# Weight slots in rows of h released two by two, one more slot over the distances, in a transformer layer in split fp32

### What is the reference?

```python
h = rmsnorm(x, g_mix)
u = h @ w_in                       # columns: fourier | q | k | v, 1024 each
y_f = fourier_mix(u_f) @ w_fourier_out
y_a = diff_attention(q, k, v, lam, slopes, g_subln, lambda_init) @ w_attn_out
gates = sigmoid(h @ w_branch_gate + b_branch_gate)
x = x + (gates[0] * y_f + gates[1] * y_a) @ w_o
h2 = rmsnorm(x, g_ffn)
x = x + (silu(h2 @ w_ffn_gate) * (h2 @ w_ffn_up)) @ w_ffn_down      # d_ff = 2816
h3 = rmsnorm(x, g_ple)
x = x + sigmoid(h3 @ w_ple_gate) * (p @ w_ple_proj)
return rmsnorm(x, g_final)
```

### Which lines change?

A third slot, over the distance table (176 KB), joins those that are released by the end of the scores, and that release now also waits until the distances have been read for the last time (`biased`). The four slots over tiles 2 to 5 of `h_hi` are no longer released all by the end of V(3,3): tiles 2 and 3 are released by V(3,1), tiles 4 and 5 by V(3,2). The result `y` moves from 176 KB to 24 KB, which the silu buffers held. The tables HIGHS and LOWS are new throughout; a few of their lines are shown.

```diff
-SCORE_SLOTS = 2
+SCORE_SLOTS = 3
 WARMING = 18
-MORE_SLOTS = 6
+MORE_SLOTS = 7
...
 HIGHS = {
...
-    ("FG", 0, 0): (75, 76), ("x1T", 1): (78, 78),
+    ("FG", 0, 0): (77, 78), ("x1T", 1): (80, 80),
...
-    ("FG", 3, 0): (104, 108), ("FG", 3, 1): (111, 111), ("gT", 2): (111, 111),
+    ("FG", 3, 0): (107, 111), ("FG", 3, 1): (111, 111), ("gT", 2): (111, 113),
...
-    ("D", 4, 0): (135, 136), ("gT", 5): (139, 139), ("D", 5, 0): (139, 140), ("D", 5, 1): (140, 141),
+    ("D", 4, 0): (137, 139), ("gT", 5): (139, 139), ("D", 5, 0): (140, 142), ("D", 5, 1): (143, 143),
...
-        raw_at = [RAW + 4 * K * r for r in range(RAW_SLOTS)] + [n * K for n in (184, 200, 8, 12, 16, 20)]
+        raw_at = [RAW + 4 * K * r for r in range(RAW_SLOTS)] + [n * K for n in (184, 200, 176, 8, 12, 16, 20)]
...
-        y = place("y", 176 * K, [P, D])
+        y = place("y", 24 * K, [P, D])
...
                 if WIDER <= j < WIDER + SCORE_SLOTS:
 
                     sp.wait_ge(score_done, 2 * HEADS)
+                    sp.wait_ge(biased, 2 * HEADS)
                 elif WIDER <= j < WIDER + MORE_SLOTS:
 
-                    sp.wait_ge(chunk_done, USED["V", PAIRS - 1, 3])
+                    dead = (j - WIDER - SCORE_SLOTS) // 2
+                    sp.wait_ge(*product_done(("V", PAIRS - 1, 1 + dead)))
```

More of the change, by code:

```diff
@@ L232 @@
 HIGHS = {
-    "turned": (2, 2, 2, 2, 2, 2, 2, 2), "squares": (2, 4, 4, 4, 4, 4, 4, 4), "roots": (5, 6, 7, 8, 8),
[38 rows of a table removed]
+    "turned": (2, 2, 2, 2, 2, 2, 2, 2), "squares": (3, 4, 4, 4, 4, 4, 4, 4), "roots": (4, 5, 5, 6, 8),
[38 rows of a table added]
     ("PG", 2, 0): (148, 148)}
 LOWS = {
-    "turned": (2, 2, 2, 2, 2, 2, 2, 4), "folds": (4, 4, 5), "roots": (5, 5, 5, 7, 9), ("Q", 0, 0): (9, 10),
[6 rows of a table removed]
+    "turned": (2, 2, 2, 2, 2, 2, 2, 4), "folds": (4, 4, 4), "roots": (5, 5, 5, 7, 7), ("Q", 0, 0): (7, 7),
[6 rows of a table added]
     ("S", 1): (41, 41, 41, 41), ("T", 0, 1): (41, 41), ("G", 2, 1): (41, 41), ("K", 2, 0): (41, 41, 41),
[2 rows of a table removed]
[2 rows of a table added]
     ("PV", 1): (44, 44), ("OS", 1): (44, 44), ("K", 3, 1): (44, 44, 44), ("ON", 1): (44, 44),
[4 rows of a table removed]
[4 rows of a table added]
     ("PV", 3): (48, 48), ("OS", 3): (48, 48), ("K", 5, 1): (48, 48, 48), ("ON", 3): (48, 48),
     ("V", 2, 0): (48, 48), ("T", 4, 0): (48, 48), ("S", 5): (48, 48, 48, 48), ("T", 4, 1): (48, 48),
[25 rows of a table removed]
[25 rows of a table added]
     ("PG", 1, 0): (148, 148), ("PG", 1, 1): (148, 148), ("PG", 2, 0): (148, 148)}
```

### What did one profiled run look like?

One profiled execution on the slowest core, in us unless ns is written; L12 is line 12 of the kernel. 1 busy time (PEld: TensorE's weight loads), 2 busy tenths in 40 slices (PEclk: granted clock), 3 DMA queues, 4 the chain that ended last, 5 costly groups with the idle time before them and its releaser, 6 DMA issues.

```text
span 448.1 us, 6452 instructions; the slowest of 8 cores (439.0 to 448.1 us)
## 1 busy us (share of the span) xinstructions
PE 429.2 (96%) x2418; PEld 366.7 (82%) x2418; DVE 318.8 (71%) x434; ACT 259.1 (58%) x362; POOL 20.9 (5%) x48
## 2 busy tenths in 40 slices
PE   7799998999999999999999999998999999998893
PEld 5589886898678899988998799986778888887783
DVE  3647799989785564247452387378999988978894
ACT  4577467758745225133522354277689876877692
POOL 0005000010000000000000000020000000000021
PEclk9899999999999999999999999999999999999898
DMA  7999639998991010210103114579999999999941
GB/s 220 311 332 321 213 128 298 312 326 252 321 301 65 1 49 1 94 48 6 42 1 94 48 47 102 195 233 310 340 343 328 306 338 345 313 318 342 343 177 47
DMA packets 26669, 91.98 MB, mean 205 GB/s; under 512 B 3472, under 2 KB 4496, under 8 KB 26640
## 3 DMA queue, kind: packets, MB, share of 16 engines
q1 hardware_dynamic: 26640, 91.58, 63.0%
HBM read 91.04 MB, written 0.52 MB: 204 GB/s over the span
## 4 chain that ended last, share of the span: by engine, by line
PE 79%; DMA 9%; DVE 6%; ACT 2%; issue 1%; POOL 1%; SPq 0%; POOLq 0%; ACTq 0%; DVEq 0%
PE banks L1267 70%; DMA w_raw<-in_stream_dram 6%; PE banks L1464 3%; PE banks L1291 3%; DMA x_raw<-in_x_turned_dram 3%; PE banks L1436 2%; DVE w_lo L957 1%; DVE v L1031 1%; DVE k_scaled L1019 1%; DVE x_tile L975 1%; DVE probs L1157 1%; DVE folded_lo L957 1%; ACT w_hi L780 0%; POOL o_rstd L711 0%; DVE probs L1115 0%
## 5 line engine op out<-in xcount | busy, mean ns | idle before, releaser
L957 DVE TENSOR_TENSOR w_lo<-w_raw,w_hi 128x1024 fp32r<-128x1024 f32 (+2 forms) x150 | 174.0, 1203 | 11.5 <-ACT w_hi L780 10.0
L780 ACT CAST w_hi<-w_raw 128x1024 fp32r<-128x1024 f32 x146 | 148.4, 1050 | 34.1 <-DMA w_raw<-in_stream_dram 17.4
L1267 PE MATMUL banks<-w_hi,h_hi 128*128 128x256 f32 (+1 forms) x304 | 92.1, 303 | 0.5 <-DVE w_lo L957 0.5
L1267 PE MATMUL banks<-w_hi,h_lo 128*128 128x256 f32 (+1 forms) x304 | 91.3, 300 | 0.0
L1267 PE MATMUL banks<-w_lo,h_hi 128*128 128x256 f32 (+1 forms) x304 | 91.2, 300 | 0.0
L1267 PEld LDWEIGHTS banks<-w_hi,h_hi 128*128 128x128 f32 x304 | 58.1, 191 | 3.3 <-issue 1.0
L1267 PEld LDWEIGHTS banks<-w_hi,h_lo 128*128 128x128 f32 x304 | 58.1, 191 | 2.0
L1267 PEld LDWEIGHTS banks<-w_lo,h_hi 128*128 128x128 f32 x304 | 58.1, 191 | 1.9
L1267 PE MATMUL banks<-h_hi,w_hi 128*128 128x512 f32 x128 | 51.4, 402 | 3.6 <-DVE h_lo L970 2.6
L1267 PE MATMUL banks<-h_hi,w_lo 128*128 128x512 f32 x128 | 50.4, 394 | 0.0
L1267 PE MATMUL banks<-h_lo,w_hi 128*128 128x512 f32 x128 | 50.4, 394 | 0.0
(11 more groups left out here) (211 smaller groups left out, 674.1 us busy)
## 6 DMA issues: line engine op xcount, KB each, us to landing
w_raw<-in_stream_dram SPq DMA_DIRECT2D x148, 512.0 KB, 10.1
x_tile<-in_x_pairs_dram SPq DMA_DIRECT2D x8, 512.0 KB, 13.6
x_raw<-in_x_turned_dram SPq DMA_DIRECT2D x7, 512.0 KB, 14.1
x_first<-in_x_first_dram SPq DMA_DIRECT2D x1, 516.0 KB, 4.8
gain_mix<-in_g_mix_dram SPq DMA_DIRECT2D x1, 512.0 KB, 17.1
gate_f<-in_b_branch_gate_dram SPq DMA_DIRECT2D x1, 512.0 KB, 5.1
distance<-const_distance_dram SPq DMA_DIRECT2D x1, 512.0 KB, 5.2
gate_a<-in_b_branch_gate_dram SPq DMA_DIRECT2D x1, 512.0 KB, 10.4
```

Source lines behind the costliest of these rows:

```text
L780: nc.scalar.copy(w_hi_buf[HI_SLOT[i]][:], w_raw[SLOT[i]][:]).then_inc(w_hi, 1)
L957: return nc.vector.tensor_tensor(dst, src, hi.bitcast(F32), ALU.subtract)
L1267: ins = nc.tensor.matmul(out_ap, a, b, start=first and q == 0, stop=last and q == 2)
```

### How long did it take before?

| what | value |
|---|---|
| median of 3 runs | 447.76 us (446.71 to 463.15) |
| time of the profiled execution | 450.24 us |
| its span, slowest core (core 2) | 448.1 us (cores 439.0 to 448.1) |
| granted clock, core 2 / other cores | 0.988 / 0.992 to 0.997 |
| PE, DVE, ACT, POOL busy | 96%, 71%, 58%, 5% |
| read from HBM | 91.04 MB, 204 GB/s over the span |
| chain that ended last | PE 79%, DMA 9%, DVE 6%, ACT 2% |

### Faster or slower?

Faster: a run takes 0.92% less time than it did.

The changed kernel takes 444.38 us in the median against 448.42 us, 8 runs each. The ratio is 0.9908 with a 95% interval of [0.9888, 0.9928]: 4.1 us less. Disturbed runs of 461 us and more are among the 8 of either kernel, and every ratio in this document leaves such runs out. The profiled execution took 444.14 us, its slowest core (core 4) 441.9 us, and the cores 438.8 to 441.9 us where they took 439.0 to 448.1 us before. The profiled execution before, 450.24 us, lies 1.8 us above its kernel's median, so the 6.2 us between the two slowest cores are more than the change gives.

What follows compares the result with a forecast made beforehand. The weight stream was taken to bound the kernel from about 300 us, TensorE staying nearly full; 2.65 us idle plus 1.4 us clock, 4.0 us at most, counted as 3.2 us: 447.8 - 3.2 = 444.6 us, range 441.5 to 448.0 us.

Steps and rivals of the forecast that it cites:

- The stream bounds the last third, and the change fills the stop with five chunks: Weight stream, unpaused from about 300 us: 7.5 of 8 us lost at 286 to 294 us get filled by five chunks.
- the 7.3 us of five chunks: Stop before 294 us: five freed slots carry 7.3 us of traffic, 1.5 us per 0.524 MB chunk at 357 GB/s.
- Everything behind lands up to 7 us earlier: Weight transfers behind the stop at 286 to 294 us: all of them land up to 7 us earlier.
- TensorE takes back at most 2.65 us of idle and 1.4 us of clock, 4.0 us, and I count 3.2 us: TensorE, 412 to 416 us: 2.65 us idle; next 4 us at clock 0.65, worth 1.4 us; 3.2 us counted.
- the cap of 4.0 us: TensorE's idle and clock loss from 412 us: together 4.0 us at most to win back.
- the cut to 3.2 us: Total gain: 3.2 us counted of 4.0, as gT's split stays and another core may end last without this hole.
- The hole is at the last gT: At the last gT, TensorE idles 2.7 us: a copy awaiting a chunk stands ahead of the silu and gT's split.
- Risk: the new tables open a second hole: Splits placed before their chunk lands or before urgent softmax or gate: second hole of 2.65 + 1.4 us, about 451 us.
- Nothing changes earlier: Before the late stretch: no gain or loss was named there, and no engine gets added work.
- a discount for other cores: Total gain: taken as 3.2 instead of 4.0 us partly because another core may end last without this hole.
- The lead: Transfers behind the filled stop: how much sooner they land, up to 7 us.

### Why was the prediction right, and where it missed?

The main cause of the outcome is that the weight stream no longer stops for about 8 us before 294 us: the time without traffic fell from 7.9 to 1.1 us in the median of the cores, and TensorE no longer waits for late chunks some 115 us later. With the new slots and the old tables the kernel took 0.9907 of the time before, the whole of the 0.9908; with the new tables and the old slots it took 1.0006. The *stretch* below is the time from the start of the last PV to the start of the last run of 78 matmuls; all that earlier transfers can change lies in it, and it fell from 129.6 to 125.8 us in the median of the cores.

- *The stream bounds the last third, and the change fills the stop with five chunks.* Right. Four windows of 2 us with DMA shares of 0.22, 0.00, 0.00 and 0.02 have 1.00, 1.02, 1.02 and 0.99 after, and the 6.8 us gained in the median core are near the 7.3 us of five chunks. The loading queue stood for 12.4 us in one wait for TensorE before, and the DMA engines ran dry under it. The Trainium skill, "DMA: Bandwidth & Descriptors", section "Anatomy of one DMA — SWDGE (gpsimd) path", says that a semaphore wait happens on the issuing sequencer before dispatch, so that the DMA engines only consume their queues; the trace is in line with that. That the first waiting load held up others that were free to go is not shown: the loads behind the four needed slots that the same quarter of V, or a later step, frees.
- *Everything behind lands up to 7 us earlier.* Too large, the step that was mis-sized. On the slowest cores of the two profiles ScalarE began the 135th copy, the one ahead of gT 4's silu, at 114.9 us after the start of the last PV before (413.21 - 298.31) and at 111.8 us after it (407.48 - 295.67): 3.1 us earlier. By 330 us the cores had moved 1.0 MB more in the median, two chunks and not five. A part was given back in new waiting for slots: on these two cores the share between 294 and 310 us fell from 0.99 to 0.82, which is 2.9 us. Another part went in transfers that ran slower at the same share, 277 to 307 GB/s on the eight cores from 310 to 320 us instead of 333 to 351; the cause of that stays open.
- *TensorE takes back at most 2.65 us of idle and 1.4 us of clock, 4.0 us, and I count 3.2 us.* The size was 4.1 us by the ratio, 3.8 us in the median core, so the cap of 4.0 us was about right and the cut to 3.2 us was not. I had cut it because another core might lack the hole. But the other cores had holes too: the stretch took 126.8 to 131.9 us before and 125.6 to 126.8 after. A term that all cores pay is not to be discounted. The clock's part was not common: over 402 to 426 us it was 0.93 on three of eight cores before and 1.00 on the others, and 1.00 on all after. The core with the 2.65 us hole showed 0.65 in the next 4 us, so a part of them ran at the lower level, 1.2 GHz. The Trainium skill, "TensorE: Matmul & The Clock Gate", section "What's actually happening", says that activity releases the throttle and 1.2 GHz is the idle state; the trace agrees for this core. But a hole does not always cost the clock: with the new tables alone one core had three idle pieces of 1.0 to 1.5 us within 12 us and stayed at 1.00, and with five splits moved behind gT 4 all eight cores waited the same 3.0 us, after which the clock fell on seven and stayed at 1.00 on one.
- *The hole is at the last gT.* On core 2, whose rows the prediction read, it was at gT 4, the last but one, whose split covers four tiles. On cores 1, 3, 4 and 6 the chain that ended last did go through the split of gT 5, the last. So the place was wrong for the core that was read, and differs from core to core. The mechanism, a split of gT behind a copy that waits for a chunk, is what the chain shows on all eight; on these four cores no silu stands between. That moving these splits back would have cured it was not shown: with five of them moved behind gT 4 the kernel took 1.0033, because the 131st chunk was then split too late.
- *Risk: the new tables open a second hole.* It did not happen. They changed 254 of 352 entries and nothing measurable, with either set of slots. The time that the prediction gave for this case, about 451 us, does not come out of its own terms: 447.8 + 2.65 + 1.4 is 451.9 us.
- *Nothing changes earlier.* The prediction said so by naming only the late stretch, and the last PV starts at 294.2 us (median core) after 294.4 us.

That the predicted 444.6 us and the measured 444.38 us agree to 0.2 us is in part luck. The gain was forecast 0.9 us too small, by a discount for other cores that was not due, and the three runs at hand put the kernel before at 447.8 us where eight runs put it at 448.4 us; the two misses cancel. The lead was overrated too (7 for 3.1 us), but it does not enter the sum: 3.1 us of lead were enough to take the holes away.

### What carries over to other kernels?

Look for stretches in which an in-order load queue waits for a buffer while a later stage runs at the full rate of the transfers; the five chunks moved into such a stop were worth 4.1 us here, 0.8 us each on average, up to where TensorE is full. Release a buffer by the last instruction that reads it (here one quarter of a product), not by the end of the step around it. Count the gain on the compute engine's idle time of all cores, not on the transfers' lead: of the 7 us put in here 3.1 us were left 115 us later. Read a stop on every core and over its whole length, since the cores reach it at different times: here it began at 278 us on one core and at 286 us on another.

### What did the runs show of the hardware?

With all cores at a granted clock of 0.88 to 0.94, five kernels that differ by up to 0.9% at 0.99 took 472.6 to 474.4 us, in no order that follows from them. The kernel with the old slots and the new tables waited for chunks 20 times at the full clock, 10.9 us in all on its slowest core from 345 us on; at the lower clock none of its cores waited for one from 350 us on.

Late transfers also made the cores uneven: they spread the eight cores over 5.1 us in one stretch of the same work, timely ones over 1.2 us and, with the old tables, 0.5 us. In the two profiles the longest stretch fell by 5.1 us and the median one by 3.8 us.

A DMA share of 1 does not fix the rate. Over the same 10 us the eight cores moved 333 to 351 GB/s before and 277 to 307 GB/s after, at shares of 0.98 to 1.01 in both.
